# Keeping the second tile's residual stream on chip between the conv mixer and the attention of a decoder layer

### What is the reference?

```python
# x (1, 16384, 1024) float32, mem (1, 256, 1024); rmsnorm over the last axis with a gain
x = x + rmsnorm(conv_mixer(rmsnorm(x, g0)), g1)          # D -> 2560 columns, -> D
x = x + rmsnorm(attention(rmsnorm(x, g), rmsnorm(mem)), g3)   # 4 heads of 256, 256 memory tokens
x = x + rmsnorm(swiglu(rmsnorm(x, g2)), g4)              # hidden 2816

def conv_mixer(h):
    b_a, c_a, v_a, glu_v, glu_g = split(h @ w_mix_in, 5)           # 512 columns each
    y_a = b_a * causal_dwconv3(c_a * v_a)
    y_b = silu(layernorm(causal_dwconv31(glu_v * sigmoid(glu_g)) + bias))
    return concat([y_a, y_b]) @ w_mix_out

def attention(h, mem_n):
    q, k, v = h @ w_q, mem_n @ w_k, mem_n @ w_v
    return softmax(q k^T / 16) v @ w_o                             # per head
```

### Which lines change?

- The second tile's eight residual blocks stay in SBUF after the conv mixer: slots 14 to 17 are new, over the conv weights, and nothing of that tile is stored to `x1_d`. Attention takes blocks 8 to 15 first and then 0 to 7 (`ORD`), and the latter are loaded from `x1_d` four blocks ahead into slots of their own. The first two blocks of attention are normalized inside the output stage.
- w_o is loaded right after the keys, and the eight `b_mm` stand before the attention loop; before, four each stood behind the scores of the first two blocks.
- At the start each load of x waits for the load two before it, and the small tables come behind x. The steps of the first stage are put in another order.
- The first feed-forward tile is prepared from the slots that attention left, without a load; later tiles are loaded some steps ahead of their preparation.
- The first output block takes its product in two halves of K, half of the channels' transposes are moved, squares write to a scrap tile (`jk`) and not to the temporary, the down weights are loaded in two parts, and the last block of all is finished in two halves.

```diff
         pb = buf([128, 3, D], BF16, Z0, ["p0", "p1", "p2"])
-        pT = buf([128, 2, 8, 128], BF16, Z0 + 10240, ["pT0", "pT1"])
-        h2T = buf([128, 2, 8, 128], BF16, Z0 + 6144, ["h2T0", "h2T1"])
-        G3 = buf([128, D], F32, Z0 + 14336, ["G3"])
+        pT = buf([128, 2, 8, 128], BF16, Z0 + 12288, ["pT0", "pT1"])
+        h2T = buf([128, 2, 8, 128], BF16, Z0 + 8192, ["h2T0", "h2T1"])
+        G3 = buf([128, D], F32, Z0 + 16640, ["G3"])
+        xy = buf([128, 3, D], F32, Z0 + 20736, ["x18", "x19", "x20"])
+        xu = buf([128, 4, D], F32, W0 + 40960, ["x14", "x15", "x16", "x17"])
         xw = buf([128, 2, D], F32, Z0 + 8192, ["x12", "x13"])
-        xq = buf([128, 4, D], F32, Z0 + 18432, ["x5", "x6", "x7", "x8"])
+        xq = buf([128, D], F32, Z0 + 18432, ["x5"])
 
...
         assert SB_BASE + o <= SB_END, o
-        xt = [xr[:, i, :] for i in range(4)] + [x4[:, :]] + [xq[:, i, :] for i in range(4)] + [xv[:, i, :] for i in range(2)] + [xg[:, :]] + [
-            xw[:, i, :] for i in range(2)]
+        xt = ([xr[:, i, :] for i in range(4)] + [x4[:, :], xq[:, :], None, None, None] + [xv[:, i, :] for i in range(2)]
+              + [xg[:, :]] + [xw[:, i, :] for i in range(2)] + [xu[:, i, :] for i in range(4)]
+              + [xy[:, i, :] for i in range(3)])
+        jnk = buf([128, D], BF16, U0 + 32768, ["jk"])
         tmt = [(tm0, sbt([128, D], BF16, C0 + 16384)), (tmp1, sbt([128, D], BF16, U0 + 26624))]
...
 
-        def post(pt, bk, xs, g, gkey, store, addeng="dve"):
+        def post(pt, bk, xs, g, gkey, store, junk=False):
             i, ss, r = rstd(128)
...
             def one():
-                square(pt[:, :], bk, tj[:, :], tk, i, ss)
+                square(pt[:, :], bk, jnk[:, :] if junk else tj[:, :], "jk" if junk else tk, i, ss)
                 finish_rstd(i, ss, r)
...
             def three():
-                tt(addeng, xt[xs], xt[xs], t[:, :], ADD, [xk, tk], [xk])
-                pend.append(store)
+                tt("dve", xt[xs], xt[xs], t[:, :], ADD, [xk, tk], [xk])
+                if store is not None:
+                    pend.append(store)
             return one, two, three
...
         dma("sp", "G0", G0[:], gain_d[GN_MIXPRE], [], ["G0"])
-        for b in range(1, 6):
-            xs0[b] = load_x(x_d[b])
-        dma("sp", "sm", sm[:], small_d, [], ["sm"])
+        for b in range(1, 8):
+            xs0[b] = load_x(x_d[b], ["x%d" % xs0[b - 2]] if b >= 3 else [])
+        dma("sp", "sm", sm[:], small_d, ["wg6"], ["sm"])
+        dma("sp", "xh", tm0[0:HALO, :], xh_d, [], ["tm0"])
         dma("sp", "wsm", wsm[:], wsm_d, [], ["wsm"])
-        xs0[6] = load_x(x_d[6])
-        dma("sp", "xh", tm0[0:HALO, :], xh_d, [], ["tm0"])
-        xs0[7] = load_x(x_d[7])
-        dma("sp", "cb", cb[:], cb_d, [], ["cb"])
         cp("dve", ident[:], idf, ["ev0"], ["ident"])
...
 
-        def n_t():
-            for c in range(4):
+        def n_t(c0, c1):
+            for c in range(c0, c1):
                 pv, bk = tbank()
...
             pt, bk = pair()
-            for n in range(2):
-                for kc in range(8):
+            for n, kc in ([(n, kc) for n in range(2) for kc in range(8)] if b else
+                          [(n, kc) for h in range(2) for n in range(2) for kc in range(4 * h, 4 * h + 4)]):
+                if True:
                     y = ya[:, kc, b * 128:(b + 1) * 128] if kc < 4 else yb[:, kc - 4, b * 128:(b + 1) * 128]
...
                        ["wout%d" % (kc // 4), yk], [bk[n]], kc == 7)
-            return post(pt, bk, xs, G1, "G1", lambda: dma("sp", "xst%d" % xs, x1_d[B], xt[xs], ["x%d" % xs],
-                                                          ["x1_%d" % B]))
+            return post(pt, bk, xs, G1, "G1", None if t == 1 else
+                        lambda: dma("sp", "xst%d" % xs, x1_d[B], xt[xs], ["x%d" % xs], ["x1_%d" % B]), t == 1)
 
...
             b_unit(2)
-            n_t()
-            fill_t()
+            n_t(0, 2)
             conv_a(3)
             b_unit(3)
+            n_t(2, 4)
+            fill_t()
 
...
 
-        def p0(b):
-            hp[b] = px2(px1(xs0[b]), xs0[b])
-
-        p0(0)
+        def q1(b):
+            pt1[b] = px1(xs0[b])
+
+        def q2(b):
+            hp[b] = px2(pt1[b], xs0[b])
+
+        q1(0)
+        q2(0)
         t_x(0, hp[0], "dve")
-        p0(1)
+        q1(1)
+        q2(1)
         t_x(1, hp[1], "dve")
+        q1(2)
         glu_part([(0, 0), (1, 0)])
-        p0(2)
+        q2(2)
         t_x(2, hp[2], "dve")
-        p0(3)
+        q1(3)
+        q2(3)
         glu_part([(0, 1), (1, 1), (2, 0), (2, 1)])
-        t_x(3, hp[3], "act")
-        p0(4)
-        t_x(4, hp[4], "dve")
-        glu_part([(3, 0), (3, 1), (4, 0), (4, 1)])
-        p0(5)
-        glu_part([(0, 2), (1, 2), (2, 2), (3, 2)])
+        q1(4)
+        t_x(3, hp[3], "dve")
+        q2(4)
+        glu_part([(3, 0), (3, 1), (0, 2), (1, 2)])
+        q1(5)
+        t_x(4, hp[4], "act")
+        q2(5)
+        glu_part([(2, 2), (3, 2), (4, 0), (4, 1)])
+        q1(6)
+        t_x(5, hp[5], "act")
+        q2(6)
         wload_c(0)
-        t_x(5, hp[5], "act")
-        glu_part([(4, 2), (5, 0), (5, 1), (5, 2)])
-        p0(6)
         glu_part([(0, 3), (1, 3), (2, 3), (3, 3)])
+        q1(7)
+        q2(7)
         wload_c(1)
+        glu_part([(4, 2), (4, 3), (5, 0), (5, 1)])
         t_x(6, hp[6], "act")
+        hx = prep(tm0[0:HALO, :], "tm0", G0, "G0", HALO)
+        glu_part([(5, 2), (5, 3)])
+        t_x(7, hp[7], "act")
+        wload_c(2)
+        g = glu(6)
+        glu_ev(6, *g)
+        t8(hst[hx], "hs%d" % hx, hh[:, :, :], ["hh"], "act", HALO)
         ts("dve", wsb[:], wsm[:], 0.5, None, MUL, None, ["wsm"], ["wsb"])
...
            ["m32"])
-        glu_part([(4, 3), (5, 3)])
-        p0(7)
-        wload_c(2)
-        hx = prep(tm0[0:HALO, :], "tm0", G0, "G0", HALO)
-        g = glu(6)
-        glu_ev(6, *g)
-        build_wc(0)
-        t_x(7, hp[7], "act")
-        t8(hst[hx], "hs%d" % hx, hh[:, :, :], ["hh"], "act", HALO)
         wload_c(3)
-        dma("sp", "G1", G1[:], gain_d[GN_MIXPOST], [], ["G1"])
         halo_z()()
         halo_expand()
-        build_wc(1)
+        build_wc(0)
         for h in range(2):
             wload("wout%d" % h, w_out[:, 4 * h:4 * h + 4, :], wout_d[:, 4 * h:4 * h + 4, :], ["wout%d" % h])
+        dma("sp", "cb", cb[:], cb_d, ["h7"], ["cb"])
+        dma("sp", "G1", G1[:], gain_d[GN_MIXPOST], [], ["G1"])
         g = glu(7)
         glu_ev(7, *g)
+        build_wc(1)
         build_wc(2)
...
                     prev[2]()
+                extra(b)
                 cur[1]()
-                extra(b)
                 prev = cur
...
         def ex0(b):
-            if b in (2, 4, 6, 7):
-                i = {2: 0, 4: 1, 6: 2, 7: 3}[b]
-                xn[i] = load_x(x_d[8 + i])
-            if b == 4:
-                pn(0)
-            if b == 6:
-                pn(1)
-                t_x(0, hp[0], "act")
+            if b in (1, 3, 5, 7):
+                xn[b // 2] = load_x(x_d[8 + b // 2])
+            if b in (3, 5, 7):
+                pn(b // 2 - 1)
+            if b in (5, 6):
+                t_x(b - 5, hp[b - 5], "act")
 
         out_stage(0, ex0)
-        t_x(1, hp[1], "act")
-        pn(2)
         flush()
...
 
-        xset[0] = [0, 1, 2, 3]
+        xset[0] = [2, 3]
         xring[0] = 0
...
                 hp[b] = prep(xt[xm[b]], "x%d" % xm[b], Gm, "Gm")
-            xset[0] = [2, 3, 0, 1, 9, 10, 4]
+            xset[0] = [0, 1, 2, 3, 14, 15, 16, 17]
             xring[0] = 0
...
         kv(wk, "wk", KT, "KT")
+        wload("wo", wo[:], wo_d, ["wo"])
         ts("dve", sm[:, SM_G2:SM_G2 + 8], sm[:, SM_G2:SM_G2 + 8], 1.0 / 16, None, MUL, None, ["sm"], ["sm"])
...
                    ["A%d" % dc])
-        wload("wo", wo[:], wo_d, ["wo"])
-        gul = list(range(4, 18)) + [0, 1, 2, 3, 20, 21]
+        dma("sp", "G3", G3[:], gain_d[GN_XAPOST], [], ["G3"])
+        gul = list(range(4, 10)) + list(range(14, 18)) + [0, 1, 2, 3, 20, 21] + list(range(10, 14))
+        ORD = list(range(8, 16)) + list(range(8))
+        XAS = [18, 19, 20, 0, 1, 2, 3, 11]
         hq = {}
...
         def load_a(i):
-            xa[i] = load_x(x1_d[i], ["x1_%d" % i])
+            xa[i] = XAS[i - 8]
+            dma("sp", "x%d" % xa[i], xt[xa[i]], x1_d[ORD[i]], ["x1_%d" % ORD[i]], ["x%d" % xa[i]])
 
...
                 gload()
-            if b >= 5:
-                load_a(b - 5)
-            if b >= 6:
-                pre_a(b - 6)
-                sca_a(b - 6)
-
+            if b in (4, 6):
+                i = b // 2 - 2
+                xa[i] = xres[i]
+                pre_a(i)
+                sca_a(i)
+
+        tset[0] = [0]
         out_stage(1, ex1)
+        for i in range(8):
+            xa[i] = xres[i]
         dma("sp", "G2", G2[:], gain_d[GN_FFPRE], [], ["G2"])
-        xset[0] = [5, 6, 7, 8, 2, 3, 0, 1]
-        xring[0] = 0
 
...
         t_a(0)
-        tset[0] = [0]
```

(100 more changed lines are left out.)

### What did one profiled run look like?

One profiled execution on the slowest core, in us unless ns is written; L12 is line 12 of the kernel. 1 busy time (PEld: TensorE's weight loads), 2 busy tenths in 40 slices (PEclk: granted clock), 3 DMA queues, 4 the chain that ended last, 5 costly groups with the idle time before them and its releaser, 6 DMA issues.

```text
span 977.7 us, 13266 instructions; the slowest of 8 cores (961.3 to 977.7 us)
## 1 busy us (share of the span) xinstructions
PE 881.8 (90%) x4936; PEld 442.7 (45%) x4936; DVE 390.0 (40%) x497; ACT 308.7 (32%) x549; POOL 136.4 (14%) x289
## 2 busy tenths in 40 slices
PE   1689989899899369898997999999999999999996
PEld 1554644446484125444443444444444444444442
DVE  1346846626626336666751322223123221222213
ACT  2232154532533346566531320123111231021110
POOL 2220113302104102222230000000000000000000
PEclk9789989999999779999999999999999999999999
DMA  9886007776977926778579801221014100220011
GB/s 192 242 112 105 1 9 222 201 162 102 189 132 158 259 58 173 181 160 217 133 141 201 195 1 44 87 86 44 1 65 130 44 22 1 87 86 1 1 44 65
DMA packets 28047, 106.33 MB, mean 109 GB/s; under 512 B 3248, under 2 KB 3376, under 8 KB 27216
## 3 DMA queue, kind: packets, MB, share of 16 engines
q1 hardware_dynamic: 20208, 72.45, 23.0%
q0 software_dynamic: 7776, 33.03, 22.8%
HBM read 113.34 MB, written 25.17 MB: 142 GB/s over the span
## 4 chain that ended last, share of the span: by engine, by line
PE 72%; DMA 7%; DVE 7%; ACT 7%; issue 4%; POOL 2%; SPq 0%; DVEq 0%; POOLq 0%; ACTq 0%
PE pp L368 69%; ACT t L348 7%; DMA t<-x 6%; DVE t L361 3%; PE pp L427 3%; POOL t L351 2%; DVE t L351 1%; DMA x<-t 1%; DVE t L355 1%; DVE t L955 1%; POOL t L355 1%; DVE t L365 1%; SPq L371 0%; DVEq L187 0%; ACT L348 0%
## 5 line engine op out<-in xcount | busy, mean ns | idle before, releaser
L368 PE MATMUL pp<-t,t 128*128 128x512 bf16 (+3 forms) x4272 | 843.0, 359 | 7.5 <-ACT t L348 6.2
L368 PEld LDWEIGHTS pp<-t,t 128*128 128x128 bf16 (+1 forms) x4272 | 400.8, 99 | 424.2 <-issue 31.0
L348 ACT ACTIVATE t<-pp 128x512 f32<-128x512 f32 (+5 forms) x232 | 179.6, 780 | 547.9 <-PE pp L368 502.6
L351 DVE TENSOR_TENSOR t<-pp,t 128x512 bf16<-128x512 f32 (+2 forms) x124 | 91.6, 743 | 231.7 <-PE pp L368 198.7
L355 POOL TENSOR_SCALAR t<-t 128x1 f32<-128x1 f32 (+2 forms) x101 | 30.5, 302 | 707.0 <-ACT t L348 696.0
L427 PE MATMUL pp<-t,t 128*128 128x128 bf16 (+1 forms) x664 | 55.0, 231 | 80.3 <-DVE t L361 40.4
L361 DVE SCALAR_TENSOR_TENSOR t<-pp,t,t 128x1024 f32<-128x1024 f32 x48 | 61.6, 1283 | 163.8 <-POOL t L351 163.8
L361 DVE SCALAR_TENSOR_TENSOR t<-t,t,t 128x1024 bf16<-128x1024 f32 (+2 forms) x51 | 65.2, 1283 | 66.2 <-POOL t L351 50.2
L427 PEld LDWEIGHTS pp<-t,t 128*128 128x128 bf16 (+1 forms) x664 | 44.5, 103 | 102.2 <-issue 94.1
L351 DVE TENSOR_TENSOR t<-t,t 128x1024 f32<-128x1024 f32 (+2 forms) x57 | 72.5, 1275 | 5.1 <-DVE t L361 4.8
L351 POOL TENSOR_TENSOR t<-t,t 128x1 f32<-128x1 f32 (+2 forms) x101 | 64.1, 634 | 15.3 <-POOL t L355 0.8
(11 more groups left out here) (25 smaller groups left out, 59.6 us busy)
## 6 DMA issues: line engine op xcount, KB each, us to landing
t<-x SPq DMA_DIRECT2D x80, 512.0 KB, 8.0
x<-t SPq DMA_DIRECT2D x32, 512.0 KB, 4.8
t<-w_gu POOLq DMA_DIRECT2D x22, 512.0 KB, 7.1
out<-t SPq DMA_DIRECT2D x16, 512.0 KB, 2.6
t<-w_dn POOLq DMA_DIRECT2D x6, 768.0 KB, 32.3
t<-gains SPq DMA_DIRECT2D x6, 512.0 KB, 9.8
t<-w_ing POOLq DMA_DIRECT2D x8, 256.0 KB, 20.3
t<-w_inc POOLq DMA_DIRECT2D x4, 512.0 KB, 7.8
```

Of the source, the lines that this page charges most:

```text
L348: S.op("act", lambda e: e.activation(out=out, in_=in_, func=func, **kw), reads, writes)
L351: S.op(eng, lambda e: e.tensor_tensor(out=out, in0=in0, in1=in1, op=op), reads, writes)
L368: S.op("pe", lambda e: e.matmul(out, lhsT=lhsT, rhs=rhs, start=start, stop=stop), reads, writes, signal)
```

### How long did it take before?

| | before |
|---|---|
| device time, median of 3 runs | 974.18 us (971.41 to 975.41) |
| time of the profiled execution | 979.28 us |
| its span on the slowest core, core 0 | 977.7 us |
| spans of the eight cores | 961.3 to 977.7 us |
| TensorE busy (core 0) | 881.8 us, 90% |
| VectorE / ScalarE / GpSimd busy | 390.0 / 308.7 / 136.4 us |
| TensorE's mean granted clock (core 0) | 0.965 |
| read from HBM / written | 113.34 MB / 25.17 MB |

### What was expected?

TensorE was taken to bound the kernel, busy for 882 of 978 us. Gains of 21 us (passage), about 10 (attention and into feed-forward), perhaps 3 (start) and 1 (last block) sum to 35 us, so 939 us, range 926 to 953.

### Faster or slower?

Run time went down by 3.2%.

| | before | changed |
|---|---|---|
| device time, median (four runs of each, same chip) | 972.79 us | 941.11 us (939.12 to 942.49) |
| ratio, 95% interval | | 0.9675 [0.9635, 0.9714] |
| span of the profiled execution, slowest core | 977.7 us (core 0) | 937.6 us (core 6) |
| spans of the eight cores | 961.3 to 977.7 us | 927.4 to 937.6 us |
| TensorE's mean granted clock, slowest core | 0.965 | 0.984 |

The kernel became 3.2% faster. To see where, both spans are cut at events that both traces show on every core: the end of the layer-norm statistics (`BATCH_NORM_AGGREGATE`) of each tile, the starts of the first, third and last row maximum of attention (`TENSOR_REDUCE`), the load of ScalarE's table after the last exponential (which starts the feed-forward part), and the last instruction. The lengths are medians over the eight cores, in us.

The account below looks back on a forecast made before the run.

Parts of the forecast that it names:

- The largest term: Passage from the conv mixer to attention: about 27 us lost there, 21 of them expected back.
- The passage gives 21 us: Conv mixer to attention: x1 on chip, early normalization and V Wo behind the stage win back 21 of about 27 us.
- one price for both: Passage: x1 on chip, first blocks normalized early and V Wo directly behind the stage give 21 us together.
- doubled: Passage: eight V Wo products, each a quarter of a 3.45 us block product, doubled, within some 20 us of work.
- The clock was part of the loss: Passage: much of TensorE's 26 busy us of 49 ran at a granted clock of 0.72.
- The start gives perhaps 3 us: Start: first x takes 12.9 us among weight loads; less traffic beside it gives perhaps 3 us.
- Nothing is given back before attention: First output stage, between the two tiles' statistics: the forecast's sum held no loss there.
- Attention and the step into the feed-forward part give 10 us: Attention into feed-forward: waits of 13.2 and 5.4 us for normalized blocks; slots and earlier loads give about 10 us.
- Halving the last block's finish gives 1 us: End of the kernel: finishing the last block in halves gives 1 us.

### Why was the prediction right?

The kernel was forecast at 939 us (926 to 953) and took 941.1 us, 31.7 us less than before, against 35 forecast. The main cause is the passage from the conv mixer to attention, 22.3 us shorter in the profiles' medians; the start is the second, 15.1 us shorter; and 5.7 us were given back between the two tiles. The largest term was right. That the total was right too is luck: the start gave 12 us more than forecast, attention and all behind it 6.7 us less (4.3 for 11), and the 5.7 us given back were not in the sum, and these three errors cancel.

- *The passage gives 21 us, since TensorE was busy for only 26 of 49 us, at a low clock, around some 20 us of work.* Right: 118.3 became 96.0 us. With the second tile's x1 sent through DRAM again it was 102.7 us, with the V Wo products put back behind the first blocks' scores 103.6 us, and with both 115.7 us. So 19.7 of the 22.3 us belong to these two parts, in nearly equal shares; 2.6 us were not traced to a part. The prediction had one price for both, and put the wait for the load first. That wait was smaller than read: 12.1 us before the first block's transposes on the profile's core, 4.8 to 12.1 us over the eight, and about 6 us more waiting for the first blocks when the load came back. The V Wo products, put behind a block's scores, wait for PSUM until ScalarE has worked through that block's exponentials, up to 3.1 us at a time. These waits are hardly longer in sum than the changed kernel's (10.9 against 9.2 us on one core); what goes with them is the clock, 0.86 instead of 1.00 over 50 us. The working is loose in two places: eight V Wo products of four matmuls each are 6.9 us at full clock, and only with them, not with the "doubled", does the work come to some 20 us; and 49 less 20 is 29 us and not 27.
- *The clock was part of the loss.* Right: over the 49 us, on the slowest cores, the granted clock rose from 0.72 and 0.73 to 0.86 and 0.93. The mean over the span rose from 0.965 to 0.984. The Trainium skill, page "TensorE: Matmul & The Clock Gate", section "What's actually happening", says that a gate halves TensorE's clock once it has been idle. The trace agrees: in the kernel before, from 323 to 336 us on core 0, in and behind the wait of 12.1 us, the granted clock was 0.50.
- *The start gives perhaps 3 us, by less traffic beside the first x.* This step failed, by its size and its cause. The stretch to the first tile's statistics became 15.1 us shorter; with the old start back it was 121.3 instead of 107.5 us, and the kernel took 952.1 us. With only the old order of the loads back it stayed at 108.8 us and the ratio was 0.9674 against 0.9675. The traffic was not the limit; the order of the steps was. By the trace, a block's square stood on ScalarE behind the tanh of a product, while TensorE's next entry was that block's transposes, so TensorE waited for square, power and scaling in line: 30.1 us of waits for scaled blocks on one core, of which 12.9 for the first, became 19.5 with 13.2 for the first. The prediction took the first load's 12.9 us as the start's price, which the change hardly touched, and did not ask what the other 17 us of waiting were. With fewer waits the clock of the stretch rose from 0.93 to 0.98, and TensorE was busy for 82.8 us instead of 88.3 with about as many instructions.
- *Nothing is given back before attention.* The prediction had no term for the first output stage, where the diff moves the second tile's preparation. That cost 5.7 us (128.3 to 134.0 us). With the old preparation back the stretch took 127.8 us and the kernel 934.5 us, 7 us less than the changed kernel.
- *Attention and the step into the feed-forward part give 10 us.* Mis-sized: with the last block's finish, from the third maximum to the end, it was 4.3 us (597.8 to 593.5). TensorE's waits of 13.2 us in attention were read as waits for normalized blocks, held by loads. By the trace of the slowest core 9.4 of them are four waits for softmax probabilities, which VectorE scales only after a block that it prepares for the feed-forward part; a load stood in front of two of the four, the longest, 3.8 and 2.8 us. The loads are gone in the changed kernel, and the four are 1.4 to 1.7 us each, 6.1 in all; of the 13.2 us 9.6 stayed. The stretch of 13 blocks became 1.2 us shorter (113.8 to 112.6 us). In the feed-forward part the loads cost one wait of 5.4 us for a block loaded late, now 0.8: its load took 25.0 us beside the down weights, and the four loads now run ahead of them, the last in 5.5 us. The Trainium skill, page "Trainium Kernel Development and Optimization", section "Key Constraints", says that the queues of SyncE and GpSimd run on the same 16 DMA engines. The trace agrees: in the 50 us with the down weights the five loads of x, on SyncE's queue, took 25.7 us in the median before. No part of this term was undone by itself.
- *Halving the last block's finish gives 1 us.* About half a microsecond: from TensorE's last matmul to the end of the span it was 8.1 us and is 7.5.

### What carries over to other kernels?

Where an engine that works in order waits at the start of a kernel, look at what stands between a block's preparation and its use in every engine's list before putting it down to the loads: here the order of the steps was worth some 12.5 us of the first stretch (121.3 to 108.8 us) and the order of the loads about 1 us. The same look tells which block a wait is for: attention's waits were for probabilities behind another block's preparation, and earlier loads took away only 3.6 of their 13.2 us. When a change moves work in several stages, compare the stretches stage by stage between events that both traces have, since a total of -32 us hid a part that made the kernel slower by 7 us and could simply be taken out. Products that do not depend on each other (weights folded into each other) belong in a row where their evictions have free engines, and not behind a product whose eviction they must wait for: here that was worth 7.6 us of the passage.

### What did the runs show that was not expected?

Many short waits went with a loss larger than their length: with the V Wo products back in the loop the waits of the passage were only 1.7 us longer in sum, the granted clock over 50 us was 0.86 instead of 1.00, that is part of the time at 1.2 instead of 2.4 GHz, and the passage took 7.6 us more. On the slowest core of that kernel the stretch from 325 to 350 us ran at 0.64, and TensorE counted as busy for 18.8 us of it. The clock also differs between cores that do the same work with the same waits: in the changed kernel three of the eight cores fell below 1.00 in the passage, and the slowest of them took 101.4 us for it where five took 96.0.

The wait for one and the same load differs from core to core: with x1 sent through DRAM the longest wait of attention's first transposes was 6.0 us on one core and 11.0 us on another, and before the change the first block's was 4.8 to 12.1 us. Much of this only moves between the first block and the second, whose waits before the change add up to 10.8 to 14.1 us on every core. So a term worked out from one core's longest wait can be too high by half, and the sum of the waits, less those that stay, is the better figure.
